# Stationary-weight products in pairs of weight windows: sixteen wide records, then sixteen narrow ones

### Which function is being tuned?

```python
proj = xn @ w_in                         # first block, (256 x 2048) @ (2048 x 6164)
u = jax.nn.relu(rms_norm(h, mlp_norm_g) @ w_up)
h = h + (u * u) @ w_down
...
u = h @ w_in                             # second block: q, two forget gates, v, g
up = dwconv3(h @ w_in, w_conv)           # feed-forward, convolved along the tokens
gate, val = jnp.split(up, 2, axis=-1)
return (jax.nn.silu(gate) * val) @ w_out
```

### What was edited?

Features windows are worked off in pairs. At the first window of a pair TensorE runs only its eight wide records, and at the second that window's eight wide records, then the narrow ones of the first, then those of the second. Both are reported done there, each after its own narrow records. Stages of TensorE that stand behind the first window of a pair now run between its wide records and those of the second window. The token products, the number of records and the order of the splits stay as they are; `products` is cut into `products` (tokens), `wide` and `narrow`.

```diff
 def window(w):
+    job, k = WINDOW[w]
+    if job.kind == "features":
+
+        wide(w)
+        if k % 2:
+            narrow(w - 1).then_inc(window_done, 1)
+            narrow(w).then_inc(window_done, 1)
+        return
     if w not in PLAN.halves:
         products(w, range(TT)).then_inc(window_done, 1)
         return
...
 def products(w, tokens):
...
-    else:
-
-        pe.wait_ge(high_ready, w + 1)
-        for cc, c in enumerate(chunks):
-            activations(cc)
-            for x in range(TT):
-                cols = slice(cc * T + x * P, cc * T + (x + 1) * P)
-                nc.tensor.matmul(J[job.buf][:, x, :], w_high[:, slot, cols],
-                                 act_both[job.act][:, c, :, :].rearrange("p a t -> p (a t)"),
-                                 start=begins and cc == 0, stop=False, skip_group_check=True)
-        pe.wait_ge(low_ready, w + 1)
-        for cc, c in enumerate(chunks):
-            for x in range(TT):
-                cols = slice(cc * T + x * P, cc * T + (x + 1) * P)
-                mm = nc.tensor.matmul(J[job.buf][:, x, T:2 * T], w_low[:, slot, cols],
-                                      act_high[job.act][:, c, :], start=False,
-                                      stop=ends and cc == job.per - 1, skip_group_check=True)
...
+def wide(w):
+    job, k = WINDOW[w]
+    first_of(w)
+    pe.wait_ge(high_ready, w + 1)
+    for cc, c in enumerate(chunks_of(w)):
+        activations(w, cc)
+        for x in range(TT):
+            cols = slice(cc * T + x * P, cc * T + (x + 1) * P)
+            nc.tensor.matmul(J[job.buf][:, x, :], w_high[:, w % AHEAD, cols],
+                             act_both[job.act][:, c, :, :].rearrange("p a t -> p (a t)"),
+                             start=k == 0 and cc == 0, stop=False, skip_group_check=True)
+
+def narrow(w):
+    job, k = WINDOW[w]
+    ends = k == job.windows - 1
+    pe.wait_ge(low_ready, w + 1)
+    for cc, c in enumerate(chunks_of(w)):
+        for x in range(TT):
+            cols = slice(cc * T + x * P, cc * T + (x + 1) * P)
+            mm = nc.tensor.matmul(J[job.buf][:, x, T:2 * T], w_low[:, w % AHEAD, cols],
+                                  act_high[job.act][:, c, :], start=False,
+                                  stop=ends and cc == job.per - 1, skip_group_check=True)
     return mm
```

More of the change, by code:

```diff
@@ L722, in window, with first_of, chunks_of, activations @@
                         products(again, (1,)).then_inc(window_done, 1)
+            def first_of(w):
+                job, k = WINDOW[w]
+                if k == 0 and job in EMPTIED:
+                    once(*EMPTIED[job])
+            def chunks_of(w):
+                job, k = WINDOW[w]
+                if job.needs and job.needs[0] == "y_low":
+                    return [job.rows[job.per * k + cc] % 8 for cc in range(job.per)]
+                return [job.chunk(job.per * k + cc) for cc in range(job.per)]
+            def activations(w, cc):
+                job, k = WINDOW[w]
+                c = job.chunk(job.per * k + cc)
+                if job.needs:
+                    kind, which = job.needs
+                    if kind == "low_made":
+                        once(kind, which * (KC // 2) + c // 2 + 1)
+                    elif kind == "u_low":
+                        once(kind, 4 * which + c // 4 + 1)
+                    elif kind == "y_low":
+                        once(kind, job.rows[job.per * k + cc] // 4 + 1)
+                    elif which == "hgrn":
+                        once(kind, 4 + c // 4 + 1)
+                    else:
+                        once(kind, O_EVENT[c // 4])
             def products(w, tokens):
@@ L726, in products @@
                 slot = w % AHEAD
[L727 to L741, removed]
-                        else:
-                            once(kind, O_EVENT[c // 4])
@@ L745, in products @@
-                begins, ends = k == 0, k == job.windows - 1
[L746 to L749, removed]
-                    pe.wait_ge(low_ready, w + 1)
-                    for cc, c in enumerate(chunks):
-                        activations(cc)
[L753 to L761, removed]
-                    pe.wait_ge(high_ready, w + 1)
-                    for cc, c in enumerate(chunks):
-                        activations(cc)
-                        for x in range(TT):
-                            cols = slice(cc * T + x * P, cc * T + (x + 1) * P)
-                            nc.tensor.matmul(J[job.buf][:, x, :], w_high[:, slot, cols],
-                                             act_both[job.act][:, c, :, :].rearrange("p a t -> p (a t)"),
-                                             start=begins and cc == 0, stop=False, skip_group_check=True)
-                    pe.wait_ge(low_ready, w + 1)
-                    for cc, c in enumerate(chunks):
-                        for x in range(TT):
-                            cols = slice(cc * T + x * P, cc * T + (x + 1) * P)
-                            mm = nc.tensor.matmul(J[job.buf][:, x, T:2 * T], w_low[:, slot, cols],
-                                                  act_high[job.act][:, c, :], start=False,
-                                                  stop=ends and cc == job.per - 1, skip_group_check=True)
@@ new lines, in products @@
+                first_of(w)
+                begins, ends = k == 0, k == job.windows - 1
+                pe.wait_ge(low_ready, w + 1)
+                for cc, c in enumerate(chunks_of(w)):
+                    activations(w, cc)
+                    for x in tokens:
+                        cols = slice(cc * COLS, (cc + 1) * COLS)
+                        ah, al = (a[job.act][:, c, x * P:(x + 1) * P] for a in (act_high, act_low))
+                        to = J[job.buf][:, x, :]
+                        nc.tensor.matmul(to, ah, w_high[:, slot, cols], start=begins and cc == 0, stop=False)
+                        nc.tensor.matmul(to, ah, w_low[:, slot, cols], start=False, stop=False)
+                        mm = nc.tensor.matmul(to, al, w_high[:, slot, cols], start=False,
+                                              stop=ends and cc == job.per - 1)
@@ new lines, in products @@
+                return mm
+            def wide(w):
+                job, k = WINDOW[w]
+                first_of(w)
+                pe.wait_ge(high_ready, w + 1)
+                for cc, c in enumerate(chunks_of(w)):
+                    activations(w, cc)
+                    for x in range(TT):
[3 more added lines that the diff above has]
+                                         start=k == 0 and cc == 0, stop=False, skip_group_check=True)
```

### Where does the old version spend its time?

How to read it: one execution, slowest core, us unless ns; L and a number is a source line. 1 busy time by engine, 2 the same in 40 slices (tenths; PEclk the granted TensorE clock), 3 DMA queues, 4 the chain that set the end, 5 groups by cost and what they waited for, 6 DMA issues and landing times.

```text
span 2526.0 us, 35903 instructions
## 1 busy us (share of the span) xinstructions
PE 2495.5 (99%) x14890; PEld 2125.4 (84%) x14890; DVE 1667.8 (66%) x1817; ACT 1232.6 (49%) x1466; POOL 28.6 (1%) x26
## 2 busy tenths in 40 slices
PE   8999999999999999999999999999999999999998
PEld 6888888888888888888888888888888888888886
DVE  6655766565565555555677777775776777777777
ACT  7555345443443443445545454544554444444443
POOL 0100000000000000000000000000000000000000
PEclk9999999999999999999999999999999999999999
DMA  9444445555555555555545454556465555555553
GB/s 383 157 163 156 159 159 176 187 188 193 191 190 192 191 191 192 186 190 185 183 154 180 155 182 154 180 172 192 159 202 184 199 190 186 191 194 186 187 192 126
DMA packets 127491, 465.84 MB, mean 184 GB/s; under 512 B 14272, under 2 KB 14528, under 8 KB 126432
## 3 DMA queue, kind: packets, MB, share of 16 engines
q1 hardware_dynamic: 127328, 463.54, 54.9%
HBM read 461.39 MB, written 2.10 MB: 183 GB/s over the span
## 4 chain that ended last, share of the span: by engine, by line
PE 89%; issue 5%; DVE 4%; ACT 2%; DMA 0%; DVEq 0%; SPq 0%; POOL 0%; ACTq 0%; POOLq 0%
PE job L768 30%; PE job L775 15%; PE job L757 13%; PE job L758 13%; PE job L759 13%; DVE slots L1564 1%; ACT w_high L1042 1%; DVE w_low L1333 1%; DVE slots L1566 1%; PE att L907 1%; PE att L791 0%; PE att L803 0%; DVE slots L1577 0%; PE att L985 0%; PE att L1003 0%
## 5 line engine op out<-in xcount | busy, mean ns | idle before, releaser
L1333 DVE TENSOR_TENSOR w_low<-raw,w_high 128x1024 fp32r<-128x1024 f32 x856 | 1041.6, 1223 | 702.1 <-ACT w_high L1042 700.6
L1042 ACT ACTIVATE w_high<-raw 128x1024 fp32r<-128x1024 f32 x856 | 902.8, 1057 | 882.8 <-PE job L759 484.7
L768 PE MATMUL job<-actA,w_high 128*128 128x512 f32 x3328 | 835.8, 393 | 0.0
L768 PEld LDWEIGHTS job<-actA,w_high 128*128 128x128 f32 x3328 | 599.5, 189 | 108.4
L775 PEld LDWEIGHTS job<-actA,w_low 128*128 128x128 f32 x3328 | 454.0, 190 | 32.6
L757 PE MATMUL job<-w_high,actB 128*128 128x512 f32 x1184 | 462.9, 391 | 10.2 <-DVE w_low L1333 10.0
L775 PE MATMUL job<-actA,w_low 128*128 128x256 f32 x3328 | 464.0, 282 | 0.0
L758 PE MATMUL job<-w_low,actB 128*128 128x512 f32 x1184 | 461.4, 390 | 0.0
L759 PE MATMUL job<-w_high,actB 128*128 128x512 f32 x1184 | 461.2, 390 | 0.0
L757 PEld LDWEIGHTS job<-w_high,actB 128*128 128x128 f32 x1184 | 222.8, 188 | 56.7 <-DVE w_low L1333 10.0
L759 PEld LDWEIGHTS job<-w_high,actB 128*128 128x128 f32 x1184 | 222.6, 188 | 46.5
(11 more groups left out here) (207 smaller groups left out, 1146.9 us busy)
## 6 DMA issues: line engine op xcount, KB each, us to landing
raw<-in_weights SPq DMA_DIRECT2D x856, 512.0 KB, 3.3
M<-in_mem_t SPq DMA_DIRECT2D x4, 512.0 KB, 7.7
slots<-in_mem SPq DMA_DIRECT2D x2, 1024.0 KB, 14.5
M<-in_x_t SPq DMA_DIRECT2D x4, 512.0 KB, 13.3
H<-in_x SPq DMA_DIRECT2D x1, 2048.0 KB, 15.0
out<-H SPq DMA_DIRECT2D x8, 256.0 KB, 3.2
slots<-in_w_small SPq DMA_DIRECT2D x1, 1024.0 KB, 13.9
slots<-in_post_mix_g SPq DMA_DIRECT2D x1, 1024.0 KB, 6.1
```

Source lines behind the costliest of these rows:

```text
L768: nc.tensor.matmul(J[job.buf][:, x, :], w_high[:, slot, cols], act_both[job.act][:, c, :, :].rearrange("p a t -> p (a t)"), start=begins a ...
L1042: nc.scalar.activation(w_high[:, s % AHEAD, :], raw[:, s % RAW_SLOTS, :], ACT.Copy)\
L1333: nc.vector.tensor_tensor(w_low[:, s % AHEAD, :], raw[:, s % RAW_SLOTS, :], w_high[:, s % AHEAD, :].bitcast(F32), ALU.subtract).then_inc(l ...
```

### How fast was the old version?

| | before |
|---|---|
| time, median of 3 runs | 2526.29 us (2526.08 to 2526.3) |
| the profiled execution: time, span | 2527.8 us, 2526.0 us |
| granted clock of TensorE, of full speed | 0.997 |
| busy share of the span: TensorE, its weight loads, VectorE, ScalarE | 99%, 84%, 66%, 49% |
| wide records (line 768): number, idle time before them | 3328, 0.0 us |
| narrow records (line 775): number, idle time before them | 3328, 0.0 us |
| all waits of TensorE that the trace lists | 20.4 us, of which 10.0 is the first weight window |
| ScalarE's split (line 1042): number, mean of one | 856, 1057 ns |
| VectorE's split (line 1333): number, mean of one | 856, 1223 ns |

### Faster or slower?

Change in run time: +0.4%.

The changed kernel takes 2536.68 us (median of 6 runs, 2536.02 to 2538.34), the kernel before 2526.18 us in the same comparison: a ratio of 1.004, 95% interval 1.0029 to 1.005. The change costs 10.5 us. The profiled execution after has a span of 2534.5 us (2526.0 before) at the same mean clock, 0.997. Its number of instructions is the same, 35,903.

A forecast was written before the change was run, and what follows sets the result against it. TensorE, busy 99% of the span, was taken to bound the kernel everywhere the change acts. The terms summed as 2526.3 - 4.2 + 6 + 1 = 2529 us, taken as 2528.0 since some waits may be filled, between 2523 and 2533.5.

The forecast's parts named there:

- The gain of the passages: In TensorE's features windows, 208 passages each way between narrow and wide records go, about 0.02 us each: 4.2 us saved, 6 at most.
- The new wait in the attention: In the memory attention, TensorE waits about 2 us for VectorE's copy behind the later split, for three heads: 6 us.
- the term for the starts of the feature stages: At the starts of the feature stages, the chunks turned last lose 0.95 us of lead: perhaps 1 us in all.
- some of these waits may be filled: Over TensorE's new waits: some may be filled, so the sum of 2529 us is taken as 2528.

### Why was the prediction wrong?

The forecast was 2528.0 us, between 2523 and 2533.5, most likely no difference; the kernel takes 2536.7 us. The main cause of the loss is the memory attention: with the pairs there alone, and the old order everywhere else, the kernel took 2536.7 us against 2526.8 us. There VectorE copies the attention's probabilities behind the split of a weight window, that split now waits for a later report of TensorE, and TensorE waits for the copy. The prediction had this path right. What failed is the sizes of its terms: the cost of the new waits in the attention and at the starts of other stages, and the share of them that was to be filled.

*The gain of the passages* was put at 4.2 us, 0.02 us for each of 208 pairs. It is there: a pair takes 5.57 us instead of 5.59, 3.8 us over the 200 pairs that got no new wait. With the old order kept in the attention's four pairs and in eight at the starts of the MLP, the recurrence and the feed-forward layer, the kernel took 2523.85 us, 3.0 us less than before.

*The new wait in the attention* was named with its mechanism and put at about 2 us for each of three heads. The trace lists three of 2.1 us, and the mechanism is shown: with all pairs kept and only the attention's logits and copies put ahead of the window's split in the queues of ScalarE and VectorE, the waits went and the time fell from 2536.7 to 2529.05 us. It was not TensorE that had too little work in between, whatever the queue; the copy stood behind a split that waited for a later report. The Trainium skill, in "TensorE: Matmul & The Clock Gate", section "Architectural detail: the array is 16× 32×32, not 1× 128×128", says that ScalarE and VectorE take their work strictly in order; the trace agrees: VectorE was idle for 4.50 us with the data of the copy ready, and then did the split first.

*The sizes were wrong, all in one direction.* First, the term for the attention was 6 us and came to 8.7. A listed wait of 2.1 us moved the next pair by 2.4 us, 7.2 for three. And after TensorE had been busy for only 15.8 of 22 us, its granted clock fell for a while (mean 0.86 over 244 to 256 us, 1.00 before), and these pairs took another 1.5 us. The traces tie this low clock to the waits: it came behind them in both kernels that had them, the changed one and the one with pairs in the attention alone, and at that place in none of the three without them. That a wait can go on costing after it has ended was not in the sum at all.

Second, the term for the starts of the feature stages was "perhaps 1 us in all", a guess that no row bore. By the starts of the pairs in the two traces it is 1.05 us at the MLP, 1.05 at the recurrence and 2.3 at the feed-forward layer, 4.4 in all. At the MLP and at the recurrence the wide records of the pair's second window reach the last chunks of activations earlier than before, and wait 0.8 us for VectorE to finish them; this is the lead that the prediction saw shrink. In the feed-forward layer a product with the norm's diagonal waits 1.5 us, by the trace behind a split once more, as in the attention; no term stood for that. Part of the 2.3, some 0.6, lies under a low clock that was there too when no pair of that layer was changed.

Third, "some of these waits may be filled" took 1 us off; nothing filled them. By starts, no pair in the trace is shorter than before by more than 0.03 us, so none gave a wait back.

The terms as measured are -3.8 + 8.7 + 4.4 + 0.7 = 10.0 us, where the forecast has 1.7; the 0.7 is a wait in a token product behind the last feed-forward pairs (0.9 us, 0.2 before), whose cause was not followed. The medians differ by 10.5. The profiled spans differ by 8.5 only, because the profiled execution before ran a stretch of token products at 88 to 92 us, ahead of every pair, at a mean clock of 0.57, which cost it 1.5 us; the one after ran it at 1.00.

### What carries over to other kernels?

Where the busiest engine's order is changed, ask when each of its reports now comes, and what stands behind the instructions that wait for that report in the other engines' queues: not only the data that the report frees, but everything later in that queue. Work that doesn't need the report belongs ahead of the instruction that does; here that was worth 7.6 us without touching TensorE's order. And on an engine without slack a wait counts in full, from start to start of the stream (2.4 us for a listed 2.1), with the lower clock that may follow it (1.5 us here).

### What did the runs show of the hardware?

In a row of three waits of 2.1 us each the granted clock fell only after the third, when TensorE was already at work again: it is 1.00 over 234 to 244 us and 0.86 over 244 to 256 us. Such waits are not the only thing that it falls behind: in the profiled execution before, TensorE was busy for 26.5 of the 28 us from 60 to 88 us, and the mean clock over 88 to 92 us was 0.57. Passing from narrow to wide records and back costs about 0.02 us per round, so sixteen in a row instead of eight gain 0.02 us in 5.59.
